# Load order and order of the first two heads in the prefix of a YOCO-style decoder step

## Chip, cores and metric

One Trainium2 chip, all 8 NeuronCores. Every core runs the same program on its share of the data: core c takes half c % 2 of prompt c // 2 and four of the 32 samples. The metric is the device time of the slowest core, in microseconds (us).

## The reference, cut to what matters

A decoder of two layers: gated linear attention (GLA), then sliding-window attention over one shared K/V. The change touches only how the state of the GLA layer at the start of a core's own tokens is made:

```
xn = rmsnorm(h, g_norm); q, k, v, r, glow = split(xn @ w_in)
logg = log_sigmoid(glow @ w_gate_up + b_gate) / 16
# per chunk of 64 tokens, b = cumsum(logg)
S_new = exp(b_last) * S + einsum(k * exp(b_last - b), v)
```

Shapes: width 2048, 4 GLA heads with keys of 256 and values of 512, 2048 tokens a prompt.

## The kernel before, in words

A core of the second half needs the GLA state after the 1024 tokens ahead of its own. It takes 7 tiles of 128 tokens (896) as a **prefix** and builds the state of each head without making their values. With S = (k * decay)^T v and v = xn Wv it is S = ((k * decay)^T xn) Wv: first MT = xn^T (k * decay), 2048 x 256 (`PM`, 8 groups of 14 products, L441), then MT^T Wv (`PS`, 2 x 16 products, L453). All cores run it; on those of the first half the prefix is zero. After it come the main tiles (9 of 128 tokens and one of the 32 sample tokens): values, queries and keys, recurrence for 4 heads, output projection, and the second layer.

Each engine's program is written out by hand, and runs in exactly that order; semaphores (`done`, `at`) order the engines among themselves. What the prefix does:

- **Loads.** SP issues ident and gvec, then the 7 prefix tiles `xf0` to `xf6` (1 MB each in f32), then waits for the first half of the key weights (`wk0`) and issues the main tiles, the constants between. POOL issues `wgu`, waits for tile 2, issues the key weights of heads 2 and 3 in two halves (`kload(0)`: `wk0` is rows k = 0 to 7, `wk1` 8 to 15; cast to bf16 on the way), waits for tile 6, issues the first value weights (`vload(0)`). `kload(1)` waits for the keys of the second head (`pkt` 1,1,1). Heads go in the order HP = 2, 3, 1, 0; "head 0" below is the first of them.
- **x tiles.** For each tile ScalarE squares and sums (`SQ`), makes the scale rs, and for odd tiles scales the tile; VectorE scales even ones. PE transposes it in two halves of eight (`XTR`, L359 and L360; banks 2 and 3 in turn), VectorE multiplies each half by g_norm into xTp (`XT`, L1136). `XU(n)` does this for main tile n, with `GLOW` after tiles 3, 6 and 10.
- **Gate.** `GLOW` is the low-rank product (L379) of a chunk; chunk 0 is tiles 0 to 3, chunk 1 tiles 4 to 6. ScalarE copies it (`glow`), `PLG` multiplies by wgu (L397; banks 6 and 7), `PE_` on ScalarE takes exp and ln, `pscan` on VectorE the running sum (L1172), `PEL` on ScalarE the exponent.
- **Keys.** `PKTP(h, c, k0, k1)` adds rows k0 to k1 of the key product of chunk c (512 or 384 columns, L409) in banks 0 and 1 (chunk 0) and 4 and 5 (chunk 1). `pkd` on VectorE multiplies by the decay, `PKN` transposes (L428), ScalarE copies (`kdnp`), then `PM` uses banks 4, 5, 0, 1 in turn.

PE's order at the start: `XTR` of tiles 0 to 5 with `GLOW` of chunk 0 after tile 4; wait for `wk0`; first half of head 0's keys for chunk 0; tile 6, `GLOW` of chunk 1; first half for chunk 1; then the gate and, from `wk1`, the second halves; then 100 products of ident by ident into bank 7 that nothing reads (L603); then per head: `PKN`, `XU`, the next head's keys, `XU`, `PM`, `XU`, `PS`.

## Time and profile before

| | us |
|---|---|
| median of 3 runs | 1270.13 (1269.12 to 1271.28) |
| the profiled execution, whole | 1268.42 |
| its span, slowest core (4) | 1266.9 |
| spans of the eight cores | 1262.2 to 1266.9 |
| PE busy | 1207.3 (95%) |
| VectorE, ScalarE busy | 580.1, 561.2 |

The profile is of one execution. Its spans run from a core's first instruction to its last. "[idle before <- X]" on a row of the timeline is how long the engine stood before it and what released it. PEclk is the granted clock of TensorE as a share of full speed, so 0.50 is 1.2 GHz and 1.00 is 2.4 GHz.

### The profile page before, as it was taken

Reading aid. Unit: us, or ns where it says so; the run is one execution under the profiler, and the core shown is the slowest. Engines: PE = TensorE matmul, PEld = TensorE weight load, DVE = VectorE, ACT = ScalarE, POOL = GpSimd, SP = SyncE. Lnnn points to the kernel's source line nnn. Section 1 sums busy time; section 2 is a strip of 40 time slices with the busy share of each in tenths; the row PEclk is TensorE's granted clock in tenths of the full one; section 3 lists DMA queues with packets and bytes.
Section 4 is the critical chain, followed back from the end, with each engine's and each line's share of the span. In section 5 each row is a group of like instructions: output and inputs, shape, how many; then the busy total and the mean of one; then the engine's idle time right before and its main releaser. Section 6 shows DMA issues by size and latency. Waiting matters only on the chain.

```text
span 1266.9 us, 23676 instructions; the slowest of 8 cores (1262.2 to 1266.9 us)
## 1 busy us (share of the span) xinstructions
PE 1207.3 (95%) x8471; PEld 657.5 (52%) x8550; DVE 580.1 (46%) x975; ACT 561.2 (44%) x1147; POOL 96.2 (8%) x130
## 2 busy tenths in 40 slices
PE   2899999999999999999999999999999999999995
PEld 2565675554454455445544454556655555554442
DVE  4464443136413632461365555532255555666237
ACT  6465432336606541652364334421147374766222
POOL 0000010000100100010001111100000000000001
PEclk9999999999999999999999999999999999999998
DMA  9958585342944474476439998637544445445869
GB/s 254 197 128 175 120 114 109 46 59 73 174 68 67 109 140 67 68 183 77 72 73 220 194 202 183 136 55 131 82 56 82 67 67 94 68 65 128 153 136 301
DMA packets 110776, 151.89 MB, mean 120 GB/s; under 512 B 5448, under 2 KB 84872, under 8 KB 108440
## 3 DMA queue, kind: packets, MB, share of 16 engines
q0 software_dynamic: 84016, 88.65, 45.9%
q1 hardware_dynamic: 26360, 61.60, 16.5%
q8 instruction: 72, 1.18, 0.4%
q14 instruction: 40, 0.33, 0.1%
q10 hardware_dynamic: 288, 0.14, 0.0%
HBM read 193.58 MB, written 29.10 MB: 176 GB/s over the span
## 4 chain that ended last, share of the span: by engine, by line
PE 92%; DMA 3%; issue 2%; ACT 2%; DVE 1%; DVEq 0%; SPq 0%; POOL 0%; ACTq 0%; POOLq 0%
PE ps L346 29%; PE ps L707 17%; PE ps L522 10%; PE ps L651 7%; PE ps L409 4%; PE ps L441 3%; PE ps L453 2%; PE ps L359 2%; PE ps L347 2%; PE ps L671 2%; DMA sb_wbuf<-w_in_a 2%; PE ps L747 1%; ACT arena L802 1%; PE ps L720 1%; PE ps L539 1%
## 5 line engine op out<-in xcount | busy, mean ns | idle before, releaser
L1136 DVE TENSOR_TENSOR arena<-ps,arena 128x512 f32<-128x512 f32 (+8 forms) x344 | 194.7, 569 | 447.8 <-PE ps L523 151.1
L802 ACT ACTIVATE arena<-arena 128x512 bf16<-128x512 f32 (+9 forms) x363 | 265.1, 751 | 272.9 <-DVE arena L1136 204.8
L346 PE MATMUL ps<-sb_wbuf,arena 128*128 128x512 bf16 x1658 | 381.1, 379 | 4.0 <-issue 1.9
L802 ACT ACTIVATE arena<-ps 128x512 bf16<-128x512 f32 (+9 forms) x343 | 176.3, 553 | 331.4 <-PE ps L347 98.6
L346 PEld LDWEIGHTS ps<-sb_wbuf,arena 128*128 128x128 bf16 (+1 forms) x1710 | 163.3, 98 | 196.1 <-issue 7.3
L707 PE MATMUL ps<-arena,sb_wbuf 128*128 128x384 bf16 (+1 forms) x1440 | 231.7, 314 | 0.0
L707 PEld LDWEIGHTS ps<-arena,sb_wbuf 128*128 128x128 bf16 x1440 | 139.0, 98 | 83.9 <-issue 13.5
L522 PE MATMUL ps<-arena,sb_wbuf 128*128 128x384 bf16 (+1 forms) x720 | 128.1, 330 | 0.0
L1136 DVE TENSOR_TENSOR arena<-ps,sb_gvec 128x512 bf16<-128x512 bf16 (+4 forms) x142 | 104.8, 777 | 49.0 <-PE ps L360 32.3
L1136 DVE TENSOR_TENSOR arena<-arena 128x1024 bf16<-128x1024 bf16 (+3 forms) x120 | 72.9, 614 | 58.9 <-ACT arena L802 54.3
L651 PE MATMUL ps<-sb_wbuf,arena 128*128 128x512 bf16 x416 | 97.0, 379 | 1.1 <-issue 0.2
L522 PEld LDWEIGHTS ps<-arena,sb_wbuf 128*128 128x128 bf16 x720 | 69.5, 98 | 47.3
L359 PE MATMUL ps<-sb_ident,arena 128*128 128x128 bf16 (+1 forms) x520 | 49.9, 230 | 29.1 <-DVE arena L1151 16.2
L1139 DVE SCALAR_TENSOR_TENSOR arena<-arena,ps 128x512 f32<-128x512 f32 x96 | 67.3, 743 | 15.5 <-PE ps L539 14.8
L359 PEld LDWEIGHTS ps<-sb_ident,arena 128*128 128x128 bf16 (+1 forms) x520 | 38.1, 104 | 51.4 <-issue 38.1
L651 PEld LDWEIGHTS ps<-sb_wbuf,arena 128*128 128x128 bf16 x432 | 40.5, 98 | 43.4 <-issue 0.8
L1538 POOL DMA_DIRECT2D sb_wbuf<-w_in_a x32 | 28.0, 886 | 415.1 <-PE ps L353 288.1
L409 PE MATMUL ps<-arena,sb_wbuf 128*128 128x384 bf16 (+1 forms) x251 | 50.2, 360 | 2.8 <-DMA sb_wbuf<-w_in_a 2.2
L441 PE MATMUL ps<-arena 128*128 128x256 bf16 x448 | 50.5, 275 | 0.2 <-DVE arena L1136 0.2
L441 PEld LDWEIGHTS ps<-arena 128*128 128x128 bf16 x448 | 43.9, 99 | 6.1 <-issue 0.6
L802 ACT ACTIVATE arena<-ps,sb_es 128x128 f32<-128x128 f32 (+1 forms) x144 | 40.3, 384 | 12.5 <-PE ps L757 12.0
L347 PE MATMUL ps<-sb_wbuf,arena 128*128 128x512 bf16 (+1 forms) x113 | 42.8, 379 | 0.1
(119 smaller groups left out, 848.7 us busy)
## 6 DMA issues: line engine op xcount, KB each, us to landing
sb_wbuf<-w_in_a POOLq DMA_DIRECT2D x26, 1024.0 KB, 17.6
arena<-xw SPq DMA_DIRECT2D x16, 1024.0 KB, 10.9
sb_wbuf<-w_in_b POOLq DMA_DIRECT2D x16, 1024.0 KB, 15.8
arena<-xw SPq DMA_DIRECT2D x36, 256.0 KB, 7.3
sb_wbuf<-w_in_a POOLq DMA_DIRECT2D x16, 512.0 KB, 21.7
arena<-st_in SPq DMA_DIRECT2D x16, 512.0 KB, 14.1
ssamp<-arena SPq DMA_DIRECT2D x16, 512.0 KB, 3.4
sb_wbuf<-w_out_a POOLq DMA_DIRECT2D x8, 1024.0 KB, 18.2
```

Of the source, the lines that this page charges most:

```text
L346: e.matmul(psum[b][:T, 0:nco], lhsT=xTt[:, k, c0:c0 + T], rhs=wt[:, k, wc:wc + nco], start=k == 0, stop=False)
L347: e.matmul(psum[b][:T, 0:nco], lhsT=xTt[:, 15, c0:c0 + T], rhs=wt[:, 15, wc:wc + nco], start=False, stop=True).then_inc(*done(*key))
L359: e.transpose(out=pv[:, j, :], in_=src(j), identity=ident[:T, :T])
L409: mm = e.matmul(psum[b][:, 0:n], lhsT=wbuf[0][:, k, wc:wc + 128], rhs=xTp[:, k, c0:c0 + n], start=k == 0, stop=k == 15)
L441: mm = e.matmul(psum[b][:, j * 256:(j + 1) * 256], lhsT=xbp[t][:, c0:c0 + 128], rhs=kdnp[:, t, :], start=t == 0, stop=t == 6)
L522: e.matmul(psum[b][:, 0:n], lhsT=wt[:, k, wc:wc + 128], rhs=xT[:, k, c0:c0 + n], start=k == 0, stop=False)
L651: e.matmul(psum[b][:, :], lhsT=ogT[:, k, c0:c0 + T], rhs=wt[:, k, :], start=k == 0, stop=False)
L707: e.matmul(psum[b][:, 0:n], lhsT=wt[:, k, blk * 128:(blk + 1) * 128], rhs=hbT[:, k, c0:c0 + n], start=k == 0, stop=False)
L802: return e.activation(out=out, in_=in_, func=func, **kw)
L1136: return e.tensor_tensor(out=out, in0=in0, in1=in1, op=op)
L1139: return e.scalar_tensor_tensor(out=out, in0=in0, scalar=scalar, in1=in1, op0=op0, op1=op1)
L1538: e.dma_start(out=wb[:, kh * 8:(kh + 1) * 8, off:off + nco], in_=src[:, kh * 8:(kh + 1) * 8, :]).then_inc(*dma(f"w{n % 2}", *name, *(() if ...
```

## The change

It orders the prefix anew, with the same products except the 100 unread ones, which go.

- SP waits for tile 3 before it issues tiles 4, 5 and 6. POOL waits for tile 5 before it issues the second half of the first key weights, and for that half's landing (not tile 6) before the first value weights.
- PE transposes tiles 0 to 3, makes `GLOW` of chunk 0, and waits for `wk0`. Then come head 0's first half of keys, tile 4, head 1's first half of keys (chunk 0, in banks 4 and 5: `PKB`), tile 5, both gate products of chunk 0 (`PLGC`), tile 6, and so on: head 1's keys and head 2's gate stand between head 0's steps. `XU` goes one tile a head later, and lies between the halves of `PM` in heads 0 and 3.
- ScalarE and VectorE follow: `PE_` is split (`PEE`, `PELN`), `pkd` is called piece by piece, and waits for the transposes of the head before; the scan of the next head waits for both chunks of its own dc.

```diff
+        PKB = {0: (0, 1, 2, 3), 1: (4, 5, 0, 1)}
...
-                    b = (0, 1, 4, 5)[2 * c + dc]
+                    b = PKB.get(h, (0, 1, 4, 5))[2 * c + dc]
...
-            for t in range(6):
+            for t in range(4):
                 XTR("p", t, 128, xbp[t])
-                if t == 4:
-                    e.wait_ge(*at("wglow",))
-                    GLOW("p", 0, xTp)
+            e.wait_ge(*at("wglow",))
+            GLOW("p", 0, xTp)
 
             e.wait_ge(*at("wk0", "k", 0))
             PKTP(0, 0, 0, 8)
+            XTR("p", 4, 128, xbp[4])
+            PKTP(1, 0, 0, 8)
+            XTR("p", 5, 128, xbp[5])
+            e.wait_ge(*at("wgu",))
+            PLGC(0, 0, 0)
+            PLGC(0, 1, 0)
             XTR("p", 6, 128, xbp[6])
+            e.wait_ge(*at("wk1", "k", 0))
+            PKTP(0, 0, 8, 12)
             GLOW("p", 1, xTp)
-            PKTP(0, 1, 0, 8)
-            e.wait_ge(*at("wgu",))
-            PLG(0, (0,))
-            e.wait_ge(*at("wk1", "k", 0))
-            PKTP(0, 0, 8, 16)
-            PLG(0, (1,))
-            PKTP(0, 1, 8, 16)
-
-            take(7, "warm")
-            for _ in range(100):
-                e.matmul(psum[7][:, 0:128], lhsT=ident[:, :], rhs=ident[:, :], start=True, stop=True)
-            for h in range(4):
+            PKTP(0, 0, 12, 16)
+            PLGC(0, 0, 1)
+            PLGC(0, 1, 1)
+            PKTP(0, 1, 0, 16)
+            PLG(1, (0,))
+            PKTP(1, 0, 8, 16)
+            PLG(1, (1,))
+            PKN(0)
+            PKTP(1, 1, 0, 16)
+            PLG(2, (0,))
+            PM(0, 0, 4)
+            XU(0)
+            PLG(2, (1,))
+            PM(0, 4, 8)
+            XU(1)
+            PS(0)
+            for h in range(1, 3):
                 PKN(h)
-                if h == 0:
-                    PLG(1, (0,))
+                XU(3 * h - 1)
+                PKT(h + 1)
+                if h == 1:
+                    PLG(3)
                 XU(3 * h)
-                if h == 0:
-                    PLG(1, (1,))
-                if h < 3:
-                    PKT(h + 1)
-                if h < 2:
-                    PLG(h + 2)
+                PM(h)
                 XU(3 * h + 1)
-                PM(h)
-                XU(3 * h + 2)
                 PS(h)
+            PKN(3)
+            XU(8)
+            PM(3, 0, 4)
+            XU(9)
+            PM(3, 4, 8)
+            XU(10)
+            PS(3)
...
             for t in range(7):
                 SQ("p", t, 128, xf[t], xbp[t], ss0, rs0)
             glow("p", 0, glowTp)
+            e.wait_ge(*at("nbn",))
+            PEE(0, 0, 0)
+            PEE(0, 1, 0)
             glow("p", 1, glowTp)
-            e.wait_ge(*at("nbn",))
-            PE_(0)
+            PEE(0, 0, 1)
+            PELN(0, 0)
+            PEE(0, 1, 1)
+            PELN(0, 1)
+            PEL(0)
+            PE_(1)
+            PKN(0)
+            PEL(1)
             SQM(0)
-            PEL(0)
...
             pscan(0, 0)
             pscan(0, 1)
+            for dc in range(2):
+                pkd(0, 0, dc)
+                pkd(0, 1, dc)
+            pscan(1, 0)
+            pscan(1, 1)
+            for dc in range(2):
+                pkd(1, 0, dc)
             scale_m(0)
-            pkd(0)
...
+            for dc in range(2):
+                pkd(1, 1, dc)
+            for q in range(4):
+                MTe(0, q)
+            XT_m(0)
+            pscan(2, 0)
...
                 for kh in range(2):
+                    if pair == 0 and kh:
+                        e.wait_ge(*at(XF["p", 5], "p", 5))
...
             kload(0)
-            e.wait_ge(*at(XF["p", 6], "p", 6))
+            e.wait_ge(*at("wk1", "k", 0))
             vload(0)
...
             for t, rows, T in PLOADS:
+                if t == 4:
+                    e.wait_ge(*at(XF["p", 3], "p", 3))
                 e.dma_start(out=xf[t][:], in_=rows).then_inc(*dma(XF["p", t], "p", t))
```

## Rows read from the trace of the kernel before

**Rows 1.** Page, chain that ended last, by engine.
```profile
PE 92%; DMA 3%; issue 2%; ACT 2%; DVE 1%; DVEq 0%; SPq 0%; POOL 0%; ACTq 0%; POOLq 0%
```

**Rows 2.** Waits of PE, core 4: four from 36 to 210, last from 210.
```profile
PE ps L359 <- ACT arena L802: 3.3, 4, 1.0
PE ps L379 <- DVE arena L1136: 2.9, 2, 2.2
...
PE ps L397 <- ACT arena L802: 1.6, 2, 0.8
PE ps L409 <- issue: 0.6, 4, 0.2
...
PE ps L747 <- DVE arena L1136: 2.2, 1, 2.2
```

**Rows 3.** Timeline of PE, core 4: start, length, line, what, idle before.
```profile
39.31 5.09 PE L409 MATMUL ps<-arena,sb_wbuf 128*128 128x512 bf16 x15 [2.20 <-DMA sb_wbuf<-w_in_a]
...
58.29 5.75 PE L603 MATMUL ps<-sb_ident 128*128 128x128 bf16 x100
...
103.42 0.94 PE L428 MATMUL ps<-sb_ident,arena 128*128 128x128 bf16 x14
...
142.81 0.94 PE L428 MATMUL ps<-sb_ident,arena 128*128 128x128 bf16 x14
...
180.01 0.94 PE L428 MATMUL ps<-sb_ident,arena 128*128 128x128 bf16 x14
...
185.57 13.13 PE L441 MATMUL ps<-arena 128*128 128x256 bf16 x112
...
205.44 3.40 PE L346 MATMUL ps<-sb_wbuf,arena 128*128 128x512 bf16 x15
```

**Rows 4.** Timeline of VectorE and ScalarE, core 4, around the 100 products.
```profile
57.99 2.02 DVE L1172 TENSOR_TENSOR_SCAN arena<-sb_one,arena 128x896 f32<-128x896 f32 x1 [2.01 <-ACT arena L802]
60.27 2.55 ACT L802 ACTIVATE arena<-arena 128x1 f32<-128x1 f32 x4
66.51 2.36 DVE L1136 TENSOR_TENSOR arena<-ps,sb_gvec 128x1024 bf16<-128x1024 bf16 x2 [1.96 <-PE ps L360]
```

**Rows 5.** Timeline of PE, core 7, then core 5 (three), then core 0.
```profile
36.06 3.61 PE L409 MATMUL ps<-arena,sb_wbuf 128*128 128x512 bf16 x16 [0.71 <-DMA sb_wbuf<-w_in_a]
...
34.38 0.93 PE L359 MATMUL ps<-sb_ident,arena 128*128 128x128 bf16 x7
...
36.04 3.61 PE L409 MATMUL ps<-arena,sb_wbuf 128*128 128x512 bf16 x16
39.49 0.55 PE L359 MATMUL ps<-sb_ident,arena 128*128 128x128 bf16 x7
...
200.98 3.40 PE L346 MATMUL ps<-sb_wbuf,arena 128*128 128x512 bf16 x15
```

**Rows 6.** Spans of the cores, with mean granted clock.
```profile
core 0: 1263.6 us, clock 0.992
```

**Rows 7.** Windows, core 4: busy per engine, then PEclk, DMA share, GB/s.
```profile
8.00:17.00 9.00, 0.84 (x9) 0.88 (x10) 1.29 (x1) 5.89 (x9) 0.00 (x0) 1.00 0.99 312
...
30.00:39.00 9.00, 5.59 (x96) 4.78 (x96) 7.85 (x8) 6.30 (x13) 1.75 (x2) 1.00 1.06 152
```

**Rows 8.** Timeline of POOL, core 4: key weights, then value weights.
```profile
17.63 1.81 POOL L1546 DMA_DIRECT2D sb_wbuf<-w_in_a  x2 [15.40 <-DMA arena<-xw]
33.09 1.75 POOL L1551 DMA_DIRECT2D sb_wbuf<-w_in_a  x2 [13.65 <-DMA arena<-xw]
```

**Rows 9.** DMA issues, 0 to 110 us: count, size, median us to landing.
```profile
sb_wbuf<-w_in_a POOLq DMA_DIRECT2D x8, 1024.0 KB, 21.1
...
sb_ident<-ident SPq DMA_DIRECT2D x1, 32.0 KB, 2.0
```

**Rows 10.** Windows, core 4, then core 6; columns as in Rows 7.
```profile
42.00:43.00 1.00, 1.00 (x3) 0.29 (x2) 0.00 (x0) 0.00 (x0) 0.00 (x0) 0.50 1.07 165
...
60.00:105.00 45.00, 41.95 (x296) 26.16 (x293) 25.04 (x27) 27.48 (x40) 2.44 (x3) 0.92 0.65 138
```

More of the change, by code:

```diff
@@ L388, in XU, with PLGC @@
                     GLOW("m", n // 3 - 1, xT)
+            def PLGC(h, dc, c):
+                c0, n = PCHUNKS[c]
+                b = take(6 + (c + dc) % 2 if h == 0 else 6 + c, "plg", h, dc, c)
+                if h == 0 and dc == 0:
+                    e.wait_ge(*at("glow", "p", c))
+                e.matmul(psum[b][:, 0:n], lhsT=wgu[:, HP[h] * 256 + dc * 128:HP[h] * 256 + (dc + 1) * 128], rhs=glowTp[0:16, c0:c0 + n],
+                         start=True, stop=True).then_inc(*done("plg", h, dc, c))
+                freed[b] = ("pnle", h, dc, c)
             def PLG(h, dcs=(0, 1)):
                 for dc in dcs:
-                    for c, (c0, n) in enumerate(PCHUNKS):
-                        b = take(6 + c, "plg", h, dc, c)
-                        if h == 0 and dc == 0:
-                            e.wait_ge(*at("glow", "p", c))
-                        e.matmul(psum[b][:, 0:n], lhsT=wgu[:, HP[h] * 256 + dc * 128:HP[h] * 256 + (dc + 1) * 128], rhs=glowTp[0:16, c0:c0 + n],
-                                 start=True, stop=True).then_inc(*done("plg", h, dc, c))
-                        freed[b] = ("pnle", h, dc, c)
+                    for c in range(2):
+                        PLGC(h, dc, c)
             def PKTP(h, c, k0, k1):
@@ L430, in PKN, with PM @@
                     freed[b] = ("kdnp", h, c)
-            def PM(h):
-                for q in range(8):
+            def PM(h, q0=0, q1=8):
+                for q in range(q0, q1):
                     b = take((4, 5, 0, 1)[q % 4], "pm", h, q)
@@ L831, in glow, with PEE, PELN @@
                 ins.then_inc(*done("glow", ph, c))
[L833 to L835 removed]
+            def PEE(h, dc, c):
+                c0, n = PCHUNKS[c]
+                e.wait_ge(*at("plg", h, dc, c))
+                if h and c == 0:
+                    e.wait_ge(*at("pcum", h - 1, dc))
+                act(gqp[:, dc, c0:c0 + n], psum[BANK["plg", h, dc, c]][:, 0:n], AF.Exp, scale=-1.0, bias=nbn[:, 2 * HP[h] + dc:2 * HP[h] + dc + 1]).then_inc(*done("pnle", h, dc, c))
+            def PELN(h, dc):
+                e.wait_ge(*at("pnle", h, dc, 1))
+                act(gqp[:, dc, :], gqp[:, dc, :], AF.Ln, bias=1.0).then_inc(*done("pnl", h, dc))
             def PE_(h):
                 for dc in range(2):
[L839 to L845 removed]
+                    PEE(h, dc, 0)
+                    PEE(h, dc, 1)
+                    PELN(h, dc)
             def PEL(h):
@@ L861, in PS @@
                     e.wait_ge(*at("ps", h, dc))
-                    act(Sf[:, HP[h], dc, :], psum[4 + dc][:, :], AF.Copy).then_inc(*done("Sp", h, dc))
+                    act(Sf[:, HP[h], dc, :], psum[BANK["ps", h, dc]][:, :], AF.Copy).then_inc(*done("Sp", h, dc))
             def values(h):
```

90 lines of the change are left out of this document (47 added, 43 removed).

## Prediction

> **What bounds the kernel now.** I read the chain that ended last first: TensorE (PE) is 92% of it, so only what PE waits for or does needlessly is worth anything [rows 1]. The waits of PE say where: from 210 us to the end the longest is 2.2 us, nearly all the others lie in the prefix (36 to 210 us) [rows 2]. PE's timeline shows the prefix [rows 3]. At 39.31 the first half of the key weights has landed and the chain takes up; PE then stops 2.16 us for the transposed tile 6, runs 100 products nobody reads (5.75 us), and only then transposes head 0's decayed keys. The 100 products stand where PE has nothing to do: ScalarE and VectorE go exp, ln, scan, exp, product in that time [rows 4]. So removing them alone gives nothing; the change must put real work there. Head 0 ends at 103.42, the two next heads take 39.39 and 37.20 us, the last 25.43, and the values projection starts at 205.44. After it the cores take nearly the same time: core 4 ends at 1266.9, 1061.5 later; core 0 at 1263.6, 1062.6 later [rows 3, 5, 6].
>
> **What is added, removed, moved.** Call K the moment the first half of the key weights is there (39.2 on core 4, about 36.1 on core 7 [rows 3, 5]).
>
> *Loads.* x tiles stream at 312 GB/s, 3.4 us for 1.05 MB; a weight half counts 1.05 MB too (as written) but goes at 152 GB/s, 6.9 us [rows 7]. The DMA engines are full from 8 us on. Before, POOL issues the weights at 17.63, when tile 2 is in, and tile 6 lands at 33.09 [rows 8]; K is then 17.6 + 4 x 3.4 + 6.9 = 38.1, measured 39.2. The change holds tiles 4 to 6 until tile 3 is in (about 17.6 + 3.4 = 21.0) and the second half until tile 5 is in. That reorders the same bytes. From 30 us on only weights move (152 GB/s x 9 us = 1.4 MB, more than one half), so beside the x tiles the weights got next to nothing. After the change they have the engines alone for the gap between tile 3's landing and tile 4's first byte, as long as a small load takes, 2.0 us (bound by a row: the ident load [rows 9]), and lose it again to tiles 4 to 6, which end before K (21.0 + 2.0 + 10.2 = 33.2, later by what the weights get). No engine goes idle, so I take K as unchanged. Bounds: +2.1 us if the gap is wasted; earlier, if the whole half went ahead of tile 4: then tile 5 is in at 17.6 + 3.4 + 6.9 + 2.0 + 6.8 = 36.7, ScalarE needs 4.7 us for it and the second half is due about 46, so PE could gain at most some 6 us. The rows are nearest to "unchanged", since tiles went first before. The Trainium skill speaks against the wait between tiles 3 and 4: DMA: Bandwidth & Descriptors, Rules for kernel authors, says to issue a DMA early and wait late so that its fixed cost overlaps. Here other traffic covers it; by the rule alone K would be 2 us late. The second half is issued at tile 5 (about 31), behind the first in the same queue, and lands at K + 7, as before. POOL's load of the value weights, formerly issued at 33.09, now stands behind that landing, 11 to 13 us later; it is read at PE's product with MT, about 90 us, so it costs nothing. The SP queue's next loads wait for the same event as before.
>
> *From K to T.* T is the end of tile 5's transposes. Tiles 4 and 5 used to be transposed before K, at no cost; now they come after it: 2 x 0.85. In return the products of both heads' first halves run back to back: 3.45 + 0.85 + 3.45 + 0.9 = 8.65 (a 16-product block is 3.61 with its drain, 3.45 to the start of what follows: core 5, 36.04 to 39.49; seven transposes 0.55 with their drain, so a tile's sixteen 0.85 [rows 5]). PE will have stopped for some 7 us before K, since its last work there is the low-rank product of tiles 0 to 3. On core 4 a stop of 2.2 us left it at 0.50 of the clock (1.2 GHz) from 41 to 43 us and the block took 5.09 instead of 3.40 [rows 3, 10]. Before about 36 us core 5's transposes take 0.93 a group of seven against 0.55 later, about half the speed [rows 5]: PE rises only in close work. So every core will start at K at the low level, and I charge 1.7: T = K + 10.35. Core 4 paid that before, the other cores did not.
>
> *From T, in PE's order.* Two gate products 0.5; wait 0.5 and 0.75 for tile 5's two halves to leave their banks (VectorE 1.18 each [rows 4]) around tile 6's transposes 0.9; 8 products 1.73; wait 0.25 for tile 6; low-rank 1.07; 8 products 1.73; gate 0.45; 32 products of 384 columns 5.25: T + 13.1. Gate 0.45, 3.45, gate 0.45, key transposes 0.94, 5.25, gate 0.45: T + 24.1. ScalarE and VectorE beside it, with the gaps of [rows 4]: second gate at 7.7, exp and ln to 10.9, scans to 13.4, exp to 14.85, last product of head 0 at 16.1; PE wants it at 17.8, so the stop that the 100 products filled is gone. Then head 1's chain: ln to 19.75, copy of keys to 21.5, scan to 21.9, exp to 24.2, first two products at 23.6 and 24.9. VectorE's queue has tile m0's scale next, which waits for ScalarE's square (24.2 to 26.8); behind it, to 28.8 and 29.3, the two products that free banks 0 and 1. PM(0)'s third group wants bank 0 at 27.5: wait 1.25. So PM's first half ends at 31.9, m0 0.85, gate 0.45, second half 6.3 (39.5), wait 0.8 for tile m1 (ScalarE: ln to 35.6, square and scaled copy to 40.3), m1 0.85, PS 6.9: T + 48.2 = K + 58.5. Before it was 103.42 - 39.31 = 64.1 [rows 3]. Saved: 5.6.
>
> *Later heads.* XU is one tile behind, so head 1 and 2 hold the same work as before (PKN, three tiles, one low-rank, keys, PM, PS), with the same wait of 0.97 for the copy of the keys' transposes and 0.82 for the gate's banks [rows 2, 3]: 39.4 and 37.2 stay. The last head now transposes a full tile more (0.9 + 0.3 wait) but the waits 0.36 and 0.79 for tile 9 lie under PM, and PM (13.13 against 12.39 for the same 112 products of head 1) may be back at 12.4: 24.8 against 25.43. Saved: 0.6. A switch to the key products costs 0.16 that I left out (four of them, 0.6 in [rows 2]); with the keys in more pieces, -0.4.
>
> Sum on core 4: 5.6 + 0.6 - 0.4 = 5.8. On the other cores the same K + 58.5 + 101.4 + 0.4, with K about 36.1 to 36.8, gives 196.4 to 197.1; core 0, the first of them before with 200.98 [rows 5], saves 4, the others more. The slowest core then ends at 199.6 + 1061.5 = 1261.1 (core 4), the next at 197 + 1062.6 = 1259.6, or 1261.3 with one stay at half clock. The profiled run took 1268.42 for a span of 1266.9; the median of the runs is 1270.13, 1.7 above. 1270.13 - 5.8 = 1264.3.
>
> **The Trainium skill against it.** Core 4's stay at 0.50 follows a stop of 2.2 us [rows 3, 10]; TensorE: Matmul & The Clock Gate, What's actually happening, says the same as a rule: the default state is throttled and activity releases it. By it the 100 products are no waste but what keeps the clock, and a new order with stops pays. That rule gives rival B.
>
> **Rivals.**
> A, the forecast, 0.64.
> B, slower: the clock. Place: PE from K to K + 58.5. With the filler gone and short waits of 0.25 to 1.25 us, PE stays at 1.2 GHz as it did from 16 to 35 us. Each microsecond of work at half level costs half a microsecond; it decides once more than 11.6 us beyond the 3.4 already charged are at half level, and at 17 us the kernel is slower by over 2.5. If the whole stretch stayed low, about 46 us of dense work would add 20: 1284. For it: the early rows. Against: waits of up to 0.97 recur on core 4 at every head and its periods stay; core 6, with 0.92 granted over 45 us, lost 1.8 (3.6 at half, [rows 10]). 0.06 for slower, 0.10 for two or three such stays, 1264.3 + 3.5 = 1267.8.
> C, weights earlier than I take: K 3 us earlier and tiles 4 to 6 still in time: 1261.3. For it: the gap; against: full engines. 0.12.
> D, the new bound is a queue: the product of MT waits for VectorE behind m0's scale and ScalarE behind copy and square, about a dozen hops from T; 0.2 more each is 2.4 us: 1266.7. 0.08. It would need 0.5 a hop to eat the gain.
> Also the second pair of key weights is issued when head 1's keys are done (T + 24, 74 us), and read at T + 51, 27 us later; such loads land in 21 us in the median [rows 9]. A late one costs one for one, at 32.8 the gain is gone. It is in B's and D's share.
>
> **Chances.** A measurement here tells about 0.2%, 2.5 us, from no change: the limit is 1267.6. Faster: A, C and D nearly whole, 0.82; same: half of B's mild form and tails of A and D, 0.11; slower 0.07. Range: down to 1260.5 (C, and no waits after T, 3.5 less), up to 1268.8 (K + 2.1 with a second stay at half level, 1.7 to 2.4).
>
> **What would show it.** No line of 100 products; PE idle 7 us or more just before the first key block, and this block at half speed at first; the transposes of head 0's keys with no wait ahead of them; K at 36 to 39; T at K + 10; the first PS over at K + 58.5 (97.8 on core 4); values from 199.6; periods of 39.4 and 37.2 kept. Wrong if K moves by over 2 us, if granted clock in 45 to 100 us is under 0.93, if PE waits over 4 us between T and PS(0), or if DMA is what PE waits for at the third head's keys.

## The result, and the profile after

The changed kernel takes 1266.25 us in the median of 14 runs, the kernel before, run beside it, 1270.52 (14 runs). The ratio is 0.9963 [0.9954, 0.9971], so 4.7 us less (3.7 to 5.8; here and below the difference is the ratio's, times the kernel before). The forecast was 5.8 less, 1264.3 on a base of 1270.13. The medians count all executions, the ratio leaves out three of the changed kernel's and one of the kernel before's, in which a part of the chip ran at a lower granted clock. Measured a second time, the changed kernel had a ratio of 0.9978 [0.9965, 0.9991] (`e7_changed` below), so two ratios that differ by 0.001 or 0.002 say little. The sign is right and the time lies in the range, but one step of the sum is wrong and others made up for part of it.

The profiled execution took 1263.63 and is the shortest of the 14. Of the eleven in the ratio four took 1267.3 to 1268.4, each with one to three cores at 1264.7 to 1266.9; none of these was traced, so what follows explains the kernel at its best.

The spans of the cores of the changed kernel, with the mean granted clock:

```profile
core 0: 1262.1 us, clock 0.992
core 1: 1259.3 us, clock 0.993
...
core 4: 1258.8 us, clock 0.995
...
core 7: 1261.3 us, clock 0.994
```

Core 4 set the time before, with 1266.9; now it is the shortest, and core 0 is the longest, 1.5 us under its own span of before [rows 6].

Waits of PE in the changed kernel, core 0, from 30 to 205 us (waiter and line, what it waits for: total, times, longest):

```profile
PE ps L380 <- DVE arena L1169: 9.3, 1, 9.3
PE ps L360 <- ACT arena L821: 3.7, 4, 1.0
PE ps L360 <- DVE arena L1169: 1.0, 2, 0.5
PE ps L446 <- DVE arena L1169: 1.0, 1, 1.0
PE ps L397 <- ACT arena L821: 0.8, 1, 0.8
PE ps L380 <- ACT arena L821: 0.3, 1, 0.3
```

This answers [rows 2]. No wait here is for the key weights. One is new and large: 9.3 us at L380, the low-rank product of chunk 0, for VectorE.

PE's first key block in the kernel before, core 0:

```profile
36.31 3.61 PE L409 MATMUL ps<-arena,sb_wbuf 128*128 128x512 bf16 x16 [0.49 <-DMA sb_wbuf<-w_in_a]
```

PE's timeline of the changed kernel, core 0 (start, length, line, what, idle before):

```profile
29.02 0.31 PE L361 MATMUL ps<-sb_ident,arena 128*128 128x128 bf16 x1
38.59 1.88 PE L380 MATMUL ps<-arena,sb_wglow 128*16 128x128 bf16 x64 [9.26 <-DVE arena L1169]
40.41 4.23 PE L414 MATMUL ps<-arena,sb_wbuf 128*128 128x512 bf16 x16
...
49.81 0.60 PE L397 MATMUL ps<-arena,sb_wgu 16*128 16x512 bf16 x2
...
67.50 0.96 PE L433 MATMUL ps<-sb_ident,arena 128*128 128x128 bf16 x14
...
78.31 3.22 PE L446 MATMUL ps<-arena 128*128 128x256 bf16 x28 [1.01 <-DVE arena L1169]
...
97.71 0.94 PE L433 MATMUL ps<-sb_ident,arena 128*128 128x128 bf16 x14
...
139.08 0.94 PE L433 MATMUL ps<-sb_ident,arena 128*128 128x128 bf16 x14
...
176.27 0.94 PE L433 MATMUL ps<-sb_ident,arena 128*128 128x128 bf16 x14
...
200.17 3.40 PE L347 MATMUL ps<-sb_wbuf,arena 128*128 128x512 bf16 x15
```

It answers [rows 3, 5]. PE transposes tile 3 until 29.3, stands still, and starts the first key block at 40.41, where core 0 began it at 36.3 before. From there the work is dense: tile 5 is transposed at 49.7, PE comes to the transposes of head 0's decayed keys at 67.50 without a wait (the 100 products filled that place before), the first `PS` is over at 97.71, 57.3 after the start of the first key block; it was 64.1 on core 4 [rows 3]. The next two heads take 41.37 and 37.19, the last 23.90.

What holds the low-rank product stands in the timelines of ScalarE and VectorE of the changed kernel, core 0:

```profile
32.20 1.91 ACT L821 ACTIVATE arena<-arena 128x2048 bf16<-128x2048 f32 x1 [5.60 <-DMA arena<-xw]
...
34.90 1.28 DVE L1184 TENSOR_SCALAR arena<-arena,sb_rs 128x2048 bf16<-128x2048 f32 x1 [6.73 <-ACT sb_rs L821]
36.10 2.35 DVE L1169 TENSOR_TENSOR arena<-ps,sb_gvec 128x1024 bf16<-128x1024 bf16 x2
```

The first row is the square of tile 4: it starts when the tile lands, at 32.20. The second is VectorE's scaling of tile 4. The third moves tile **3** out of its banks. PE had finished tile 3 seven microseconds before, but VectorE's program has the scaling of tile 4 ahead of it, so tile 3 waits for tile 4's load, and with it the low-rank product and the first keys.

Why tile 4 is late: windows (busy per engine, then PEclk, DMA share, GB/s) of core 0 of the kernel before, of core 0 of the changed kernel, and of its core 1.

```profile
19.00:21.00 2.00, 1.02 (x10) 0.76 (x8) 0.51 (x1) 1.82 (x5) 0.00 (x0) 1.00 0.99 373
```

```profile
19.00:21.00 2.00, 1.20 (x12) 1.23 (x13) 1.26 (x3) 2.00 (x2) 0.00 (x0) 1.00 0.19 28
21.00:23.00 2.00, 0.67 (x7) 0.40 (x4) 0.87 (x1) 1.82 (x5) 0.00 (x0) 1.00 0.84 119
```

```profile
19.00:21.00 2.00, 1.28 (x13) 1.02 (x10) 0.25 (x1) 1.82 (x5) 0.00 (x0) 1.00 0.95 138
21.00:23.00 2.00, 0.00 (x0) 0.00 (x0) 2.00 (x2) 1.82 (x4) 0.00 (x0) 1.00 1.26 245
```

"No engine goes idle" is wrong on core 0: its DMA engines stand nearly still for 2 us, at a share of 0.19 where it was 0.99 before. On core 1 they stay busy, though with 138 GB/s. So it is on all four pairs of neighbours: in the first of 0 and 1, 2 and 3, 4 and 5, 6 and 7 or in the second, the engines idle (0.00 to 0.37 in the window from 20 to 21 us), and in the other they are full. Tile 4 lands at 32.2 to 33.0 on the cores with the gap (0, 3, 5 and 7 in this execution), at 30.0 to 30.4 on the others; by the prediction's terms it would be 21.0 + 2.0 + 3.4 = 26.4, later by what the weights get. The first key block starts at 40.4 to 41.2 and at 38.7 to 38.9.

The DMA queues of the changed kernel tell more. What POOL's queue, with the weights, moved from 19 to 21 us (packets, MB, share of the engines), core 0, then core 1:

```profile
q0 software_dynamic: 7, 0.01, 13.2%
```

```profile
q0 software_dynamic: 270, 0.28, 94.7%
```

On core 0 the weights have hardly begun to move. Followed in steps of 0.25 us, their packets come in number from 20.5 to 21.0 us onwards on the cores with the gap, some 3 us behind POOL's issue, and from 18.3 to 19.0 onwards on the others. Tile 4, which SP issues at 18.8 to 20.2 on all cores, has its first packets 5.3 to 6.3 us later on the cores with the gap and 3.2 to 3.7 later on the others. In the prediction this term was 2.0. And in each pair the core with the gap is the one on which POOL issued the weights later, counted from its own start: so it is in all 16 pairs of four traces (this one, `e1_xt3_first`, `e7_changed`, `e11_sp_wait_only`).

### The profile page after: what moved, and what is told of

The parts are those of the page before. It is cut to its first block, busy times and chain, and to the rows that moved or that the text cites. A ratio compares the mean times of both kernels' runs of the same rounds, so it can differ in the third digit from the quotient of the medians.

```text
span 1262.1 us, 23565 instructions; the slowest of 8 cores (1258.8 to 1262.1 us)
## 1 busy us (share of the span) xinstructions
PE 1204.7 (95%) x8450; PEld 649.7 (51%) x8450; DVE 579.5 (46%) x975; ACT 560.8 (44%) x1147; POOL 96.1 (8%) x130
## 3 DMA queue, kind: packets, MB, share of 16 engines
q8 instruction: 72, 1.18, 0.4%
## 4 chain that ended last, share of the span: by engine, by line
PE 93%; DMA 2%; ACT 2%; issue 1%; DVE 1%; DVEq 0%; SPq 0%; POOL 0%; ACTq 0%; POOLq 0%
PE ps L347 30%; PE ps L726 17%; PE ps L527 10%; PE ps L670 7%; PE ps L414 4%; PE ps L446 4%; DMA arena<-xw 2%; PE ps L360 2%; PE ps L458 2%; PE ps L348 2%; PE ps L690 2%; PE ps L766 2%; PE ps L739 1%; ACT arena L821 1%; PE ps L544 1%; PE ps L550 1%
## 5 line engine op out<-in xcount | busy, mean ns | idle before, releaser
L821 ACT ACTIVATE arena<-arena 128x512 bf16<-128x512 f32 (+8 forms) x363 | 265.0, 750 | 279.7 <-DVE arena L1169 204.8
L347 PE MATMUL ps<-sb_wbuf,arena 128*128 128x512 bf16 (+1 forms) x1710 | 388.1, 379 | 0.0
L726 PE MATMUL ps<-arena,sb_wbuf 128*128 128x384 bf16 (+1 forms) x1440 | 231.7, 314 | 0.0
L527 PE MATMUL ps<-arena,sb_wbuf 128*128 128x384 bf16 (+1 forms) x720 | 128.1, 330 | 0.0
L670 PE MATMUL ps<-sb_wbuf,arena 128*128 128x512 bf16 x432 | 99.2, 379 | 0.1
L360 PE MATMUL ps<-sb_ident,arena 128*128 128x128 bf16 (+1 forms) x520 | 48.3, 225 | 28.3 <-DVE arena L1184 16.5
L360 PEld LDWEIGHTS ps<-sb_ident,arena 128*128 128x128 bf16 (+1 forms) x520 | 37.0, 102 | 50.6 <-issue 37.1
L414 PE MATMUL ps<-arena,sb_wbuf 128*128 128x512 bf16 (+1 forms) x256 | 50.5, 355 | 0.0
L348 PE MATMUL ps<-sb_wbuf,arena 128*128 128x512 bf16 x114 | 43.2, 379 | 0.0
## 6 DMA issues: line engine op xcount, KB each, us to landing
arena<-st_in SPq DMA_DIRECT2D x16, 512.0 KB, 14.4
```

Of the source, the lines that this page charges most:

```text
L347: e.matmul(psum[b][:T, 0:nco], lhsT=xTt[:, k, c0:c0 + T], rhs=wt[:, k, wc:wc + nco], start=k == 0, stop=False)
L348: e.matmul(psum[b][:T, 0:nco], lhsT=xTt[:, 15, c0:c0 + T], rhs=wt[:, 15, wc:wc + nco], start=False, stop=True).then_inc(*done(*key))
L360: e.transpose(out=pv[:, j, :], in_=src(j), identity=ident[:T, :T])
L414: mm = e.matmul(psum[b][:, 0:n], lhsT=wbuf[0][:, k, wc:wc + 128], rhs=xTp[:, k, c0:c0 + n], start=k == 0, stop=k == 15)
L527: e.matmul(psum[b][:, 0:n], lhsT=wt[:, k, wc:wc + 128], rhs=xT[:, k, c0:c0 + n], start=k == 0, stop=False)
L670: e.matmul(psum[b][:, :], lhsT=ogT[:, k, c0:c0 + T], rhs=wt[:, k, :], start=k == 0, stop=False)
```

## The experiments

The kernels ran on three chips, each beside the kernel before on its chip (1267.47, 1268.03 and 1268.42 in the median). "The changed kernel" is the base of the diffs except where the kernel before is named. First the theories. **Order**: the gain is real products in the place of the 100 unread ones. **Loads**: the waits of SP and POOL cost what the first key block is late. **VectorE's order**: this lateness comes from the scaling of tile 4 ahead of tile 3's move. **Clock**: PE's idle time ahead of the first keys costs by half speed behind it.

### Load waits alone, and the new order without them

`e4_loads_only` is the kernel before with the three load waits (SP's for tile 3, POOL's for tile 5 and for the landed second half):

```diff
+                if t == 4:
+                    e.wait_ge(*at(XF["p", 3], "p", 3))
...
+                    if pair == 0 and kh:
+                        e.wait_ge(*at(XF["p", 5], "p", 5))
...
-            e.wait_ge(*at(XF["p", 6], "p", 6))
+            e.wait_ge(*at("wk1", "k", 0))
```

> The kernel before with the change's three load waits alone (tiles 4 to 6 behind tile 3, second half weights behind tile 5, value weights behind the second half). Theory L: tile 5 is needed ahead of the first key block here, and comes 5 us later than before; block at 40 to 43 instead of 36 to 37 and 3 to 5 us slower than the kernel before. Rival N: within 1 us of it.

1273.70, ratio 1.0037 [1.0022, 1.0051]: 4.7 us slower. Its first key block starts at 39.5 to 44.0 and its values at 205.7 to 209.3. PE's timeline of this kernel, core 6, the longest:

```profile
35.17 0.91 PE L359 MATMUL ps<-sb_ident,arena 128*128 128x128 bf16 x7 [6.71 <-DVE arena L1136]
...
40.69 0.90 PE L359 MATMUL ps<-sb_ident,arena 128*128 128x128 bf16 x7 [1.56 <-ACT arena L802]
...
42.35 4.43 PE L409 MATMUL ps<-arena,sb_wbuf 128*128 128x512 bf16 x16
```

In the old order tiles 4 and 5 stand ahead of the keys, and late tiles hold PE. The load waits taken alone are a loss.

`e2_loads_as_before` is the reverse: the new order, the diff above undone.

> The changed kernel with the loads of the kernel before: tiles 0 to 6 issued in one go, both halves of the first key weights at tile 2, the value weights at tile 6. Order of the work unchanged. Theory L (the load order costs: on the changed kernel tile 4 lands 5 us later than worked out, VectorE's queue has tile 4's scale ahead of tile 3's last step, and the half weights land 2 us late): the first key block starts at 36 to 37 on all cores instead of 38.7 to 41.2, and the kernel is 2.5 to 4 us faster than the changed one, near 1263. Rival N (the load order is neutral or carries part of the gain): 1266 or above.

1263.56, ratio 0.9967 [0.9956, 0.9978]. The low-rank product now runs at 31 to 33 us, and the first keys start at 35.3 to 36.6 on seven cores, 39.57 on core 0. That is 2 to 4 us earlier than in the changed kernel, and the values start at 195.0 to 197.2 on six cores. Yet the time is that of the changed kernel. Two cores are late: core 0, whose first weights land only at 39.57, has its values at 199.66, and core 7, the longest, has them at 202.04. PE's timeline of this kernel, core 7, at the third head's keys:

```profile
94.87 0.94 PE L433 MATMUL ps<-sb_ident,arena 128*128 128x128 bf16 x14
...
101.01 13.95 PE L414 MATMUL ps<-arena,sb_wbuf 128*128 128x512 bf16 x64 [2.91 <-DMA sb_wbuf<-w_in_a]
```

Core 7's span is 1262.4, those of the others 1255.9 to 1260.1. It waits 2.91 us for the second pair of key weights, and behind the wait the granted clock is 0.66 in the window from 100 to 105 us, so the 64 products take 13.95 instead of 12.27. POOL issued them at 71.26; they were there 29.7 us later, where the prediction had 27 us of room and a median of 21 [rows 9]. PE is earlier, the load is not. (That one core of eight has its first weights near 39.5 with the loads of before is nothing new: on core 4 of the kernel before it was 39.3.)

### Which of the load waits

`e11_sp_wait_only` keeps only SP's wait for tile 3, `e12_pool_waits_only` only the two of POOL.

```diff
# SP's wait only
-                    if pair == 0 and kh:
-                        e.wait_ge(*at(XF["p", 5], "p", 5))
...
-            e.wait_ge(*at("wk1", "k", 0))
+            e.wait_ge(*at(XF["p", 6], "p", 6))
```

```diff
# POOL's waits only
-                if t == 4:
-                    e.wait_ge(*at(XF["p", 3], "p", 3))
```

> The changed kernel with the SP wait alone (tiles 4 to 6 behind tile 3); both weight halves issued at tile 2, value weights at tile 6. Theory: it is this wait that leaves the DMA engines idle at 19 to 21 us (share 0.19 on one core of each pair) and makes tile 4 land at 29 to 33; start of the first key block 38.7 to 41 as in the changed kernel, same time within 1.5 us. Rival: the idle comes from the weights' side, tile 4 lands by 28.

> The changed kernel with POOL's waits alone (second half behind tile 5, value weights behind the second half), tiles 0 to 6 issued in one go. Theory: no idle DMA at 19 to 21 us, tile 4 in time, the first key block at 35.3 to 37 as in e2; time that of e2 or, with the second pair of key weights meeting other traffic, up to 2 us more. Rival: POOL's waits cost as well, block after 38.

The first took 1264.13, ratio 0.9969 [0.9958, 0.9980]; the first keys start at 37.9 to 41.3, as in the changed kernel. The second took 1263.61, ratio 0.9963 [0.9953, 0.9973]; they start at 36.1 to 37.5. Windows of core 1 of the two kernels, in this order, show that SP's wait is what idles the DMA engines:

```profile
19.00:21.00 2.00, 1.87 (x16) 1.63 (x16) 0.64 (x3) 1.91 (x3) 0.45 (x1) 1.00 0.09 4
```

```profile
19.00:21.00 2.00, 1.58 (x16) 1.61 (x16) 0.88 (x3) 2.00 (x3) 0.00 (x0) 1.00 0.94 307
```

The gap is there on one core of each pair in every kernel with SP's wait, and on no core of the three looked at without it (`e12_pool_waits_only`, `e2_loads_as_before`, the kernel before). The kernel with POOL's waits alone then pays at the third head's keys, as the order without load waits does. Core 5 of it:

```profile
100.97 13.84 PE L414 MATMUL ps<-arena,sb_wbuf 128*128 128x512 bf16 x64 [3.18 <-DMA sb_wbuf<-w_in_a]
```

### Is it VectorE's order, or the weights?

`e1_xt3_first` moves tile 3 out ahead of the scaling of tile 4, and keeps the load waits:

```diff
             for t in range(7):
+                if t == 4:
+                    XT("p", 3, 128, xTp)
                 scale("p", t, 128, xf[t], xbp[t], rs0)
...
-                if t:
+                if t and t != 4:
                     XT("p", t - 1, 128, xTp)
```

> The changed kernel, loads and all, with one line moved: VectorE moves tile 3 out of its banks ahead of tile 4's scale. Theory L: the low-rank product runs at about 30 instead of 36 to 39, the first key block starts when the half weights are there, 38 to 39.5 on all cores, that is up to 2 us earlier on the four cores that were late (0, 3, 5, 7) and the same on the others; the slowest core gains 1 to 1.5: 1265. Rival N (the weights are what is late everywhere): the block starts as before, no change.

1263.66, ratio 0.9969 [0.9958, 0.9981]. The low-rank product comes at 29.0 to 30.3 on every core, so the wait of 9.3 us was indeed VectorE's order. But the gain is not there: the ratio is that of the changed kernel within its interval, since what PE waits for then is not the same everywhere. PE's timeline of this kernel, core 0:

```profile
29.22 1.88 PE L380 MATMUL ps<-arena,sb_wglow 128*16 128x128 bf16 x64 [1.48 <-DVE arena L1169]
35.63 5.47 PE L414 MATMUL ps<-arena,sb_wbuf 128*128 128x512 bf16 x15 [4.52 <-DMA sb_wbuf<-w_in_a]
```

and of its core 4:

```profile
30.05 1.88 PE L380 MATMUL ps<-arena,sb_wglow 128*16 128x128 bf16 x64 [1.48 <-DVE arena L1169]
39.85 5.81 PE L414 MATMUL ps<-arena,sb_wbuf 128*128 128x512 bf16 x16 [7.92 <-DMA sb_wbuf<-w_in_a]
```

Here K shows itself for the first time with the new loads. On cores 0, 3, 5 and 7 it is 35.1 to 36.1, on 1, 2, 4 and 6 it is 39.8 to 40.9, and the latter are those whose DMA engines idle at 19 to 20 us in this execution (share 0.02 to 0.13; 1.05 to 1.13 on the others), with tile 4 at 32.1 to 32.8 against 29.2 to 29.8. So on the cores with the gap tile 4 and the weights are both late, and both gates open near 40 us. Removing one leaves the other, and the slowest core gains nothing that can be told. The theory of VectorE's order alone is refuted, as an account of the total: moving tile 3 out early brings the first keys at least 1.3 us forward on the cores without the gap (38.7 to 38.9 in the changed kernel above, 37.4 to 38.4 in `e7_changed`, 36.1 at the latest now), and on those with it the weights hold them.

### The clock

`e3_no_filler` is the kernel before without the 100 unread products; nothing else is changed.

```diff
-            take(7, "warm")
-            for _ in range(100):
-                e.matmul(psum[7][:, 0:128], lhsT=ident[:, :], rhs=ident[:, :], start=True, stop=True)
```

> The kernel before without its 100 unread products, nothing else. Theory of the prediction: they stand in a wait, so the time is that of the kernel before within 1 us. Rival B (they keep the clock): TensorE stands 5.7 us, falls to 1.2 GHz and loses 1.7 to 3.4 us after it: 1272 to 1274.

1270.71, ratio 1.0027 [1.0017, 1.0037]: 3.4 us **slower**, where the prediction said that this alone gives nothing. PE's timeline of the kernel before, core 2 (the first 8 of its 14 transposes), then of this kernel, core 2, then its windows:

```profile
61.34 0.61 PE L428 MATMUL ps<-sb_ident,arena 128*128 128x128 bf16 x8
```

```profile
61.01 1.72 PE L428 MATMUL ps<-sb_ident,arena 128*128 128x128 bf16 x14 [6.55 <-DVE arena L1133]
...
66.19 13.82 PE L409 MATMUL ps<-arena,sb_wbuf 128*128 128x512 bf16 x64
```

```profile
58.00:62.00 4.00, 0.99 (x10) 0.87 (x11) 3.50 (x5) 1.87 (x3) 0.00 (x0) 0.64 1.16 192
62.00:75.00 13.00, 13.00 (x62) 6.10 (x62) 6.89 (x5) 12.08 (x17) 0.00 (x0) 0.72 0.37 100
```

PE stood for 6.55 us and then worked at a granted clock of 0.64 to 0.72, in part at the 1.2 GHz level: 14 transposes take 1.72 instead of 0.94 [rows 3], and the 64 key products 13.82, where they took 12.28 on cores 0, 1, 3, 5 and 7 before. With the filler the same transposes started at 61.34, so the wait ends at nearly the same time with and without it; what differs is the speed of what follows. It is so on every core: PE stands for 5.4 to 6.8 us, and the transposes take 1.72. The mechanism of rival B is real, and the filler paid for itself. The Trainium skill (TensorE: Matmul & The Clock Gate, What's actually happening) has PE throttled by default and activity releasing it; these rows agree.

`e8_filler_early` asks whether the idle time ahead of the first keys costs the same way: the changed kernel with 100 unread products between the transposes of tile 3 and the low-rank product.

```diff
+            take(7, "warm")
+            for _ in range(100):
+                e.matmul(psum[7][:, 0:128], lhsT=ident[:, :], rhs=ident[:, :], start=True, stop=True)
             e.wait_ge(*at("wglow",))
             GLOW("p", 0, xTp)
```

> The changed kernel with the 100 unread products of the kernel before put back, but at another place: between tile 3's transposes and the low-rank product, where TensorE waits 8 to 11 us. Theory: they cost nothing there (7.2 us, the first half of it at half clock), and TensorE is at its high level when the keys start: the low-rank product takes 1.4 instead of 1.9, the first key block 3.6 instead of 4.0 to 5.3, so 1 to 2 us less than the changed kernel. Rival (the clock falls in the rest of the wait anyway): no change.

1264.42, ratio 0.9968 [0.9956, 0.9980], against 0.9978 [0.9965, 0.9991] for the changed kernel on the same chip: no difference that can be told. Where the tile comes soon after the filler it works. Core 6 of this kernel:

```profile
27.44 5.89 PE L592 MATMUL ps<-sb_ident 128*128 128x128 bf16 x100
35.31 1.07 PE L380 MATMUL ps<-arena,sb_wglow 128*16 128x128 bf16 x64 [1.98 <-DVE arena L1172]
36.46 3.61 PE L414 MATMUL ps<-arena,sb_wbuf 128*128 128x512 bf16 x16
```

and core 4, where the wait behind it is still 4.21:

```profile
28.47 7.23 PE L592 MATMUL ps<-sb_ident 128*128 128x128 bf16 x100
39.91 1.89 PE L380 MATMUL ps<-arena,sb_wglow 128*16 128x128 bf16 x64 [4.21 <-DVE arena L1172]
```

and core 3:

```profile
39.12 1.10 PE L380 MATMUL ps<-arena,sb_wglow 128*16 128x128 bf16 x64 [4.27 <-DVE arena L1172]
```

On core 6 the low-rank product takes 1.07 and the key block 3.61, its full speed; on core 4 the low-rank product takes 1.89, as without filler. So on all cores: with 0.97 to 2.03 us of waiting behind the filler (0, 2, 5 and 6) both run at full speed; with 2.69 to 4.27 us (1, 3, 4 and 7) the key block takes 4.34 to 5.17 and the low-rank product 1.88 or 1.89, but 1.10 on core 3 after the longest of these waits. The cores that end last (4, 7, 1 and 3) are those with the late tile, so the time doesn't move.

### Taking away one lateness after the other

`e5_tiles45_first` is the new order with the loads of before, and tiles 4 and 5 transposed ahead of the first keys as before (the low-rank product behind tile 4):

```diff
-            for t in range(4):
+            for t in range(6):
                 XTR("p", t, 128, xbp[t])
...
-            XTR("p", 4, 128, xbp[4])
             PKTP(1, 0, 0, 8)
-            XTR("p", 5, 128, xbp[5])
```

> As e2, and TensorE transposes tiles 4 and 5 before it waits for the half weights, as in the kernel before, and not between the key blocks. Theory L: the first key block starts no later than in e2, 1.7 us of transposes leave the path, and TensorE is at its high level again when the block starts (another 0.6 to 1.7): 2 to 3 us faster than e2, near 1260.5. Rival: with the transposes gone from between the key blocks, the chain over ScalarE and VectorE becomes what TensorE waits for, and the time is that of e2.

1259.40, ratio 0.9940 [0.9927, 0.9953]. The keys start at 35.7 to 37.8 and 32 products follow in one piece, on core 1:

```profile
35.68 7.08 PE L414 MATMUL ps<-arena,sb_wbuf 128*128 128x512 bf16 x32
```

On the same chip this is 3.4 us better than `e2_loads_as_before` (the ratios' intervals don't overlap), more than any other step but the new order itself. From the start of the first keys to the end of the first `PS` it takes 54.1 to 54.6 us, against 58.0 to 59.5: 1.7 of it is the transposes of tiles 4 and 5, and 1.3 to 2.7 is the clock, by the durations: the first 16 key products took 4.92 to 6.32 there instead of 3.61, and run at full speed here, behind these transposes. So with these loads the place of the two tiles behind the first keys, which was part of the change, cost more than it gave. Seven cores have their values at 190.9 to 195.0 and spans of 1252.0 to 1255.8; core 2 has 199.16 and 1259.5, with this row of its timeline:

```profile
97.50 14.43 PE L414 MATMUL ps<-arena,sb_wbuf 128*128 128x512 bf16 x64 [3.02 <-DMA sb_wbuf<-w_in_a]
```

So the load of the second pair is again what holds the last core. (Cores 0, 4 and 6 too take 41.1 to 43.1 us for the second head.) `e6_split_wait` adds to this kernel that the third head's keys wait for each half by itself, both chunks on rows 0 to 7 first; `e9_split_only` puts the same on `e2_loads_as_before`.

```diff
                 if h == 2:
                     e.wait_ge(*at("wk0", "k", 1))
+                    for c in range(2):
+                        PKTP(h, c, 0, 8)
                     e.wait_ge(*at("wk1", "k", 1))
+                    for c in range(2):
+                        PKTP(h, c, 8, 16)
+                    return
```

> As e5 (loads of the kernel before, tiles 4 and 5 transposed ahead of the wait), and the third head's keys wait for each half of their weights by itself: the first halves of both chunks run on the first half weights, only then TensorE waits for the second. In e5 three cores waited 1.3 to 3.0 us there for the weights, one fell to half clock after it, and each lost up to 6.9 us in that head. Theory: with 6.9 us of work before the second wait it is gone on all cores, the head takes 39.8 on every core, and the slowest core gains 2 to 5: ratio 0.990 to 0.992 to the kernel before. Rival (the first half is as late as both): as e5, 0.994.

> As e2 (loads of the kernel before, tiles 4 and 5 still transposed between the key blocks) with the split wait for the third head's weights. Theory: the wait of 2.9 us at the third head's keys and the half clock after it are gone, and the gain of the loads shows in the slowest core: 1.5 to 3 us less than e2, ratio 0.9945; the step from here to e6 (0.992) is then the 1.7 us of tiles 4 and 5 and the clock at the first block. Rival: the split wait is worth nothing without the earlier start, ratio as e2, 0.997.

`e6_split_wait` took 1257.93, ratio 0.9919 [0.9906, 0.9932]; its interval and that of `e5_tiles45_first` overlap a little, so this step is likely and not certain. The first 32 products need only half of the load, and no wait for weights is left there; on core 0, the longest (1256.5):

```profile
95.67 0.55 PE L360 MATMUL ps<-sb_ident,arena 128*128 128x128 bf16 x7 [0.97 <-ACT arena L825]
...
96.82 12.27 PE L414 MATMUL ps<-arena,sb_wbuf 128*128 128x512 bf16 x64
```

The second head takes 39.76 on six cores, and 41.1 and 41.4 on cores 5 and 6.

`e9_split_only` took 1262.60, ratio 0.9958 [0.9944, 0.9972], against 0.9967 for the same kernel without the split: the intervals overlap, and the 1.5 to 3 us that were expected are not shown. The period of the second head is 39.76 on all its cores, so the stop is gone, and the values start at 195.6 to 197.7 everywhere. Core 0 ends last all the same, with 1261.1, 1.9 above the next: its part behind the values took 1064.0 us, where the other cores took 1059.9 to 1063.2.

`e7_changed` is the changed kernel again, on the chip of `e6_split_wait` and `e8_filler_early`.

> The changed kernel itself, for the comparison on one chip with the three that follow. Ratio to the kernel before 0.996.

1264.17, ratio 0.9978 [0.9965, 0.9991]; the interval overlaps with that of the first measurement, and the difference comes to 2.8 us here and 4.7 there. Keys start at 37.4 to 38.4 on cores 1, 3, 5 and 7 and at 40.1 to 41.8 on 0, 2, 4 and 6, again split by pairs.

`e10_transposes_later` goes on from `e6_split_wait`. The transposes of the decayed keys of the second and third head move behind the first x tile and into the next head's keys, so that PE does not wait 0.97 for ScalarE's copy; ScalarE squares the next tile ahead of that copy.

```diff
-                PKN(h)
                 XU(3 * h - 1)
...
+                    PKTP(h, 0, 0, 8)
+                    PKN(h - 1)
+                    PKTP(h, 1, 0, 8)
```

> As e6, and for the second and third head the transposes of the decayed keys stand behind the next x tile and the next head's first key block, so that ScalarE's copy out of banks 2 and 3 is not waited for (0.97 and 0.31 us in each of these heads in all kernels so far). Theory: 1.28 us less in each of the two heads, 2.6 in sum: ratio 0.990. Rival: VectorE's products of the next head, which wait for these transposes, come late and the wait moves to PM: ratio as e6.

1255.27, ratio 0.9898 [0.9881, 0.9914], from four executions: 13 us less than before, and the fastest of all. The step from `e6_split_wait` is 2.7 us, as expected, but the intervals overlap, and the two ran on different chips. Waits of PE in this kernel, core 3 (the longest), 30 to 205 us:

```profile
PE ps L360 <- DVE arena L1178: 2.4, 1, 2.4
PE ps L360 <- ACT arena L827: 1.9, 2, 1.0
```

The four waits for ScalarE at L360, 3.7 in all, are two of 1.9 in all. The first row is a wait ahead of a tile's transposes at 31.23; the first keys start at 36.95, when PE has waited 0.22 for their weights, so this wait costs nothing.

## Why the prediction was right, and where it was not

**The gain's place: right.** Real work in the place of the 100 products, 5.6 us at the first `PS`, was the main term. From the first key block to the end of the first `PS` all cores take 57.2 to 58.4 where 58.5 was forecast, against 62.9 to 66.7 before. What the first keys lost (3.0 us on average over the cores) and what this stretch gained (6.6) leave some 3.6. The walk from tile 5's transposes on gave 48.2; core 0 took 48.0. The wait for bank 0 is 1.01 (1.25), that for tile m1 0.80 (0.8), those for tile 5's halves 0.50 and 0.53 (0.5 and 0.75).

**K unchanged, "no engine goes idle": the step that failed.** The prediction's own sign, "wrong if K moves by over 2 us", has come true. On the four cores with the gap SP's wait leaves the DMA engines at a share of 0.05 to 0.21 over 2 us; with tile 3 moved out early, K is 39.8 to 40.9 there and 35.1 to 36.1 on the others (`e1_xt3_first`). I had asked what else was queued, and one half of the weights was; but on these cores its packets begin only at 20.5 to 21.0 us, and tile 4's own first packets come 3.2 to 6.3 us after its issue, where the term was 2.0, read from a load of 32 KB. The bound of +2.1 for a wasted gap was too small as well: the difference between the two kinds of core is 3.6 to 5.8 us, and against the 36.3 of core 0 before K is 3.4 to 4.6 later. Why one core of each pair waits and its neighbour does not was not tried; that it is the one which issues the weights later goes with it in 16 pairs of 16, and is no proof. The Trainium skill's rule to issue early and wait late (DMA: Bandwidth & Descriptors, Rules for kernel authors) was set aside by the argument that other traffic covers the wait; the rows at 19 to 21 us are on the rule's side.

**A second fault in the same step: VectorE's queue.** I took PE's last work before K, the low-rank product of tiles 0 to 3, as free of tile 4. VectorE's program holds tile 3's move behind tile 4's scaling, and PE waits 8.1 to 10.7 us for it on every core. Holding tile 4 back thus holds the low-rank product and the first key block. I walked the queue of VectorE from T on, and not ahead of it. The two together put the first key block of core 0 at 40.41 instead of 36.3: 4.1 us. The second half of the weights was off too, without a price: it was issued at 36.5 on core 0 and had landed by 48.8 (about 31 and K + 7 in the prediction), 3.7 us before PE came to it; the value weights, issued at 48.83, were there in time as well.

**The 100 products "alone give nothing": wrong**, by 3.4 us (`e3_no_filler`). The term did not enter the sum, since the change puts work there; PE comes to the transposes at 67.50 without a wait there, as forecast. After this stop, of 5.4 to 6.8 us, rival B's price is paid on every core; after the waits of under 1 us in the later heads six cores keep the clock and two do not. Two of B's figures are too low: core 6's 0.92 over 45 us is a loss of 3.6 us, not 1.8 (0.96 over 40 us on core 0 of the changed kernel went with 1.6), and 46 us of dense work wholly at half level would add near 40 us, not 20 (1.72 for 0.94). Neither enters the sum.

**The charge of 1.7 for the first key block at half level** is 0.4 to 1.7 as measured (blocks of 4.04 to 5.32 instead of 3.61). It comes on every core, as forecast, behind an idle time of 8 to 11 us. The low-rank product ahead of it runs slowly too, 1.88 instead of the 1.07 of core 6 in `e8_filler_early`; before, it was as slow, but tile 5's transposes stood between it and the keys, and now the keys of the late cores follow right behind it. The granted clock reads 1.00 in these windows all the same (core 3, 41 to 44 us), as it does from 16 to 36 us where the transposes take 0.93; that the level is low is told by the durations, and by `e8_filler_early`, where the block is as slow on cores 3 and 4 and the granted clock reads 0.51 and 0.50 from 40 to 42 us. From 45 to 100 us it is 1.00 on all cores, with full-speed durations.

**Later heads.** The periods 39.4 and 37.2 are 39.8 and 37.2 on six cores. Cores 0 and 6 take 41.4 for the second head with a granted clock of 0.96 from 105 to 145 us, one stay at half level, as the "one stay" for core 0 in the sum; before, cores 1, 3 and 5 had one there (41.1). The last head takes 23.9 to 24.6 (24.8 forecast), but it took 23.9 on four cores before as well. From the end of the first `PS` to the values it is 102.5 on core 0 and 100.9 to 101.5 on the cores without the stay (101.8 forecast), after 100.5 to 102.1 before: little was gained here.

**The sum.** For core 0 the prediction had 36.3 + 58.5 + 101.8 = 196.6; it was 40.41 + 57.30 + 102.46 = 200.17. Core 4, which set the time before because its weights came at 39.2, had its K late and was forecast at 199.6; in this execution it was 198.3. On core 7, the latest to start its values, it was 41.19 + 58.24 + 100.90 = 200.33: against the 199.6 that the prediction had for core 4, K is 2.0 later and the later heads 0.9 shorter. That the total is only 1 us off in the difference is in part luck. The prediction took the slowest core as one with a late K, from another cause (39.2, its weights), and all cores but that one as early; instead four cores came at 40.4 to 41.2 and the rest at 38.7 to 38.9.

**The second pair of key weights: named, its size about right, and placed under rivals B and D.** It does not appear on any core in the two traces of the changed kernel, where PE is late by the 2 to 4 us of the first key block. It appears in full when that lateness is taken away (2.91, 3.18 and 3.02 us on the slowest core of three kernels, with 1.6 to 2.2 for the clock behind it). It is a part of why `e2_loads_as_before` is 2 to 4 us ahead at the first keys and no faster at the end; with the stop taken out (`e9_split_only`) only 1 us came back, within the intervals, so the rest is not explained.

**A reading.** Nearly all of PE's waits were said to lie in the prefix. On core 4 they come to 11.3 us from 36 to 210 us and to 6.3 after it; no term of the sum rests on it.

What stays open: what the cores of a pair have in common that makes the later one wait; which of the later heads' waits ends in a stay at half level; what makes some executions of the changed kernel 3 us longer; and how much of the 4.7 us that the load waits cost in the old order is the wait of SP, for that was tried only in the new one.

## What to carry to other kernels

When a load is held back, walk every in-order queue that mentions its tile, the engines' too: an instruction for a **different** tile that stands behind it is held as well. A gap between two transfers is free only if the trace shows that other queues can fill it on every core, so look at each core, as the slowest one sets the time. When work is moved earlier, list the next load with a deadline and its slack, and make the consumer wait for it in halves. Work that can be done ahead of a wait for a load, as the transposes of tiles 4 and 5, is better left there: here it cost nothing, and the products behind it ran at full speed.

## What the hardware showed that was not expected

- One core of each neighbouring pair, in either position, shows idle DMA engines while SP waits (from 19 to 21 us a share of 0.02 to 0.31 with 4 to 34 GB/s, in six traces), while the other has a share of 0.94 to 1.18 with 112 to 194 GB/s; it changes from run to run which one it is. In four of them, 16 pairs, it is always the one on which POOL issued its load later, and that load's packets begin at 20.5 to 21.0 us, against 18.0 to 19.0 on the other.
- Removing 100 products that nobody reads makes the kernel 3.4 us slower: after a stop of 6.55 us PE does 14 transposes in 1.72 instead of 0.94 us, and after stops of 2.9 to 3.2 us 64 products took 13.8 to 14.4 instead of 12.27.
- Behind 100 unread products and 0.97 to 2.03 us of waiting 64 small products took 1.07 on four cores; behind 2.69, 3.95 and 4.21 us they took 1.88 or 1.89, but behind 4.27 us on a fourth core 1.10.
- The second pair of key weights took 29.7 us from issue to use in one core's run, where such loads had a median of 21.1 before.
